# Turning the modulation of a second norm in two bursts of transposes instead of summing it with one-column matmuls

## The chip, the cores and the metric

The kernel runs on 1 core of one Trainium2 chip. What is measured is the device time of one execution in microseconds (us), from the runs of the same kernel on the chip. Engines: PE is TensorE (PEld its weight loads), DVE is VectorE, ACT is ScalarE, POOL is GpSimd, SP is SyncE, whose queue issues the loads.

## The reference, cut to what matters

Two residual layers on x (256 tokens x 2048). In every layer a vector `mod` of 12,288 numbers, made from one input c by a matrix product, shifts, scales and gates the norms. This case is about the second norm of layer 0, the one before its SwiGLU feed-forward:

```
c_act = silu(c)                                        # (1, 2048)
mod = c_act @ ada_w[layer] + ada_b[layer]              # (1, 6 * 2048)
sh_m, sc_m, g_m, sh_f, sc_f, g_f = split(mod, 6)
...
h = rmsnorm(x, norm_ffn[layer]) * (1 + sc_f) + sh_f
x = x + g_f * ((silu(h @ w_gate) * (h @ w_up)) @ w_down)
```

## The kernel before, in words

**Weights and units.** Every weight matrix streams through as pieces of 128 x 1024 f32 (512 KB). Two pieces are a unit, and the whole program is 388 units (`U_END`). ACT copies each piece to a rounded `whi` (L585), DVE subtracts to get the rest `wlo` (L956), and PE multiplies: a unit is 24 matmuls of 512 columns (L1415 to L1417), 12 for each of the two blocks of 128 tokens, t = 0 first in the units that this case is about. Each engine has its own program in the same order of units, joined by semaphores; nothing is rescheduled later, so each engine takes its instructions as they are written.

**The modulation.** The matrix `ada_w` is 384 tiles of 128 x 1024. DVE multiplies each tile by its silu(c) column and adds it up in `acc` (`ada_op`, L984 for the first tile of a job, L988 for the others), mostly two tiles a unit (`ADA_PACE`). A job (an entry of `ADA`) is one part of `mod`. Shift and scale of the second norm of layer 0 are four jobs of 16 tiles, one for each quarter q of the features: jobs 5 to 8 with q = 0 to 3. When a job is done, `acc` still holds 128 partial sums (one for each partition) for each of 1024 columns: 4 blocks of 128 for the shift, 4 for the scale. `reduce_cols` (L1466 to L1472) sums them over the partitions: 8 matmuls, each with a block of `acc` as the 128 x 128 stationary operand and a column of ones as the moving one, into 8 columns of PSUM bank 7. DVE then adds the bias (`keep_cols`, L1006) and makes the gain `gsc` (`quarter_gain`, L1031). Later jobs of layer 1 are larger and are already done in another way: `turn_cols` (L1474) transposes 4 blocks of `acc` with the identity into the same bank, and `keep_turned` (L1011, L1014) adds along the free axis; each of those jobs takes two such halves, in two neighbouring units.

**The second norm (k = 1).** The feed-forward starts at unit 60 (`U_F0`). Its first 32 units go by quarters of the features: units 60 to 67 need the product h of quarter 0, units 68 to 75 that of quarter 1, units 76 to 83 quarter 2, units 84 to 91 quarter 3. So PE waits at its first matmul of units 68, 76 and 84 for `h_ready` of the quarter's first token block (t = 0), and 12 matmuls later for that of t = 1. `F_TURNS` names the unit in which a quarter is made: 65, 73 and 81 for q = 1, 2, 3. Such a unit goes like this:

- PE, after the unit's 24 matmuls: `norm_turn` transposes 2 x 4 blocks of the normed x (L1506, `xn`), then `reduce_ada` does the job's `reduce_cols` (L1470).
- ACT: copies one piece, evicts the PSUM of the unit (L614) and, from unit 66 on, seeds that of two units later (L620), copies the second piece, and then scales and shifts the eight transposed blocks (`norm_scaled`, L660), which waits for `gsc` and `mod`. After that it norms the next x blocks (L647) and goes on with the next unit.
- DVE: `wlo` of two pieces, `keep_cols` and `quarter_gain`, the unit's `ada_op`s, and only then `norm_lo` for t = 0 and t = 1: a cast (L1057) and a subtraction (L1051) each, which makes h.

The unit of a reduction comes from `ADA_REDUCE`: two units after the job's last tile was given to DVE, and where `halves(j)` asks for more than one, in the units that follow.

Of the kernel before, what the change touches and what calls it, by code (L numbers as in the profile page):

```python
# [10 lines left out]
ALU = mybir.AluOpType  # L11
ACT = mybir.ActivationFunctionType
AX_X = mybir.AxisListType.X
# [32 lines left out]
U_IN, U_OUT, U_F0, U_CI, U_CO, U_F1, U_END = 0, 44, 60, 192, 240, 256, 388  # L46
# [63 lines left out]
def chunk_frames(f, half):  # L110

    at = [{}, {}, {}]
    for i, c in enumerate(half):
# [9 lines left out]
ADA = ([(0, SH_M, q) for q in range(4)] + [(0, G_M, None)]  # L123
       + [(0, SH_F, q) for q in range(4)] + [(0, G_F, None)]
       + [(1, w, None) for w in (SH_M, SH_F, G_M, G_F)])
QUARTERS = 4
QUARTER_OF = {j: (k, q) for k, w in ((0, SH_M), (1, SH_F)) for q in range(4) for j in (ADA.index((0, w, q)),)}
GATES = ((0, G_M), (0, G_F), (1, G_M), (1, G_F))

QUADS = [j for j, (layer, which, n) in enumerate(ADA) if layer and which in (SH_M, SH_F)]  # L130
PAIRS = [j for j, (layer, which, n) in enumerate(ADA) if which in (G_M, G_F)]
STEPS = [4 * KT if j in QUADS else 2 * KT if j in PAIRS else KT for j in range(len(ADA))]
OPS = [(j, k) for j in range(len(ADA)) for k in range(STEPS[j])]
# [9 lines left out]

def halves(j):

    return 1 if j in QUARTER_OF else 4 if j in PAIRS else 2


def cols_done(layer, which, n):
# [43 lines left out]
ADA_REDUCE = {}  # L193
# [2 lines left out]
    free = [v for v in range(u, U_END) if v - 4 not in SCORE_UNIT and v not in BOUNDARY and not (is_row(j) and v - 4 in BOUNDARY)]  # L196
    ADA_REDUCE[j] = tuple(free[:halves(j)])

F_TURNS = {max(ADA_REDUCE[j][0], U_F0 + q + 1): q for j, (k, q) in QUARTER_OF.items() if k and q}
ADA_AT = {u: [(j, n) for j, at in ADA_REDUCE.items() for n, v in enumerate(at) if v == u] for u in range(U_END)}  # L200
REDUCED = [(q, 0) for q in range(QUARTERS)] + [r for u in range(U_END) for r in ADA_AT[u]]
RED_INDEX = {r: n for n, r in enumerate(REDUCED)}
ROWS_BEFORE = {r: sum(is_row(j) for j, n in REDUCED[:i]) for i, r in enumerate(REDUCED)}
COLS_BEFORE = {r: i - ROWS_BEFORE[r] for i, r in enumerate(REDUCED)}
# [43 lines left out]
def reduced_by(u):  # L248

    done = [is_row(j) for v in range(u + 1) for j, n in ADA_AT[v]]  # L250
    return sum(done), len(done) - sum(done)


def heads_by(u):
# [8 lines left out]
def mod_column(layer, which, n):  # L263
    return 6 * KT * layer + KT * which + n


def decoder_kernel(nc, x_in, c_col, pos, ada_w, ada_b, g_mix, g_ffn, w_in, sgu_w, sgu_b, w_out,
                   conv_in, conv_w, conv_out, ff_gate, ff_up, ff_down, g_fin, freq_in, ident_in, pair_in, bias_in,
                   mask_in, out):
    with ExitStack() as ctx:  # L270
# [57 lines left out]
        mod = sb("mod", [P, 12 * KT])  # L328
        adab = sb("adab", [P, 12 * KT])
# [623 lines left out]
        def _(ve):  # L953
# [54 lines left out]
            def keep_turned(j, n):  # L1008

                ve.wait_ge(red_done, RED_INDEX[j, n] + 1)  # L1010
                nc.vector.tensor_reduce(csum[:, :], ps[:, ADA_BANK, :].rearrange("p (m r) -> p m r", m=16), AX_X, ALU.add)\  # L1011
                    .then_inc(cols_summed, 1)
                ve.wait_ge(cols_summed, COLS_BEFORE[j, n] - len(QUARTER_OF) + 1)
                nc.vector.tensor_tensor(quad_columns(mod, j, n), csum[:, :].rearrange("p (m q) -> p q m", m=4),  # L1014
                                        quad_columns(adab, j, n), ALU.add)\
                    .then_inc(mod_done, 1)
                ve.wait_ge(mod_done, COLS_BEFORE[j, n] + 1)

            def keep_mod(u):
                for j, n in ADA_AT[u]:  # L1020
                    if j in QUARTER_OF:
                        keep_cols(j)
                        quarter_gain(j)
                    elif not is_row(j):
                        keep_turned(j, n)
# [376 lines left out]
        def _(pe):  # L1402
# [91 lines left out]
            def reduce_ada(u):  # L1494
                for j, n in ADA_AT[u]:
                    if heads_by(u):
                        pe.wait_ge(o_ready, min(HEADS, heads_by(u)))
                    if is_row(j):
                        reduce_row(j, n)
                    elif j in QUARTER_OF:  # L1500
                        reduce_cols(j)
                    else:
                        turn_cols(j, n)
# [310 lines left out]
```

## Time and profile before

| | us |
|---|---|
| median of 3 runs | 2254.2 |
| lowest, highest of them | 2254.04, 2255.33 |
| the profiled execution | 2254.79 |
| its span (first to last instruction) | 2253.0 |
| granted TensorE clock, mean | 0.999 |

| engine | busy us | share of the span |
|---|---|---|
| PE | 2212.4 | 98% |
| PEld | 1834.9 | 81% |
| DVE | 1614.3 | 72% |
| ACT | 1153.6 | 51% |
| POOL | 101.6 | 5% |

A row of a timeline gives the start in us from the span's start, the length of the row's work in us, the engine, the line, the operation with out<-in, and how many instructions were merged (x8); in square brackets the time the engine sat idle before it and what ended the wait. PE's starts are exact, and its matmuls overlap: one of 512 columns shows 0.39 us, while the next starts about 0.23 us later. So costs on PE are read from start to start. One fp32 matmul of `reduce_cols` leaves two records, so a reduction shows as x16.

### The profile page before, as it was taken

The page shows a single profiled execution, that of the slowest core. Times are in us where ns is not written, and L with a number is a line of the kernel's source. Part 1 is how long each engine was busy: PE and PEld are TensorE (multiplying, and loading weights), DVE is VectorE, ACT ScalarE, POOL GpSimd, SP SyncE. Part 2 cuts the span into 40 slices and gives each one's busy share as a digit, 9 for nine tenths or more (in the row PEclk, how much of TensorE's full clock was granted, in tenths as well). Part 3 has the DMA queues.
Part 4 walks back from the last instruction along what each step waited for, and adds up shares of the span by engine and source line. Part 5 has one row for each costly group of instructions (what it writes and reads, how often), then busy time and mean ns, then how long its engine had stood idle before and what let it go on. Part 6 is the DMA issues. An engine that isn't in the chain of part 4 may idle for free.

```text
span 2253.0 us, 26591 instructions
## 1 busy us (share of the span) xinstructions
PE 2212.4 (98%) x10069; PEld 1834.9 (81%) x10069; DVE 1614.3 (72%) x1608; ACT 1153.6 (51%) x1533; POOL 101.6 (5%) x71
## 2 busy tenths in 40 slices
PE   4999999999999999999999999999999999999998
PEld 3888888788888888888888888888888888888887
DVE  6888899888887777777778778877555454545455
ACT  5688775687544344444474444556444433344443
POOL 0003201000000100000100000010000010000010
PEclk9999999999999999999999999999999999999999
DMA  9999789799888888888978888877766666666664
GB/s 355 360 368 351 274 281 346 291 359 320 311 313 301 307 310 303 303 296 299 312 238 299 310 301 306 298 256 262 241 208 193 188 191 191 198 184 192 190 191 140
DMA packets 170607, 616.00 MB, mean 273 GB/s; under 512 B 20080, under 2 KB 20464, under 8 KB 170096
## 3 DMA queue, kind: packets, MB, share of 16 engines
q1 hardware_dynamic: 168752, 613.55, 79.5%
q8 instruction: 80, 1.31, 0.2%
q10 hardware_dynamic: 1728, 0.76, 0.1%
q14 instruction: 47, 0.39, 0.0%
HBM read 612.13 MB, written 2.10 MB: 273 GB/s over the span
## 4 chain that ended last, share of the span: by engine, by line
PE 95%; DVE 3%; DMA 1%; issue 1%; ACT 0%; SPq 0%; ACTq 0%; DVEq 0%
PE ps L1415 30%; PE ps L1417 30%; PE ps L1416 30%; PE ps L1506 2%; DVE acc L988 1%; DVE wlo L956 1%; DMA ada<-ada_w 1%; PE ps L1470 1%; PE ps L1491 0%; PE ps L1647 0%; PE ps L1596 0%; DVE tmp L1124 0%; PE ps L1485 0%; PE ps L1646 0%; PE ps L1598 0%
## 5 line engine op out<-in xcount | busy, mean ns | idle before, releaser
L956 DVE TENSOR_TENSOR wlo<-raw,whi 128x1024 fp32r<-128x1024 f32 x776 | 938.5, 1237 | 291.8 <-ACT whi L585 290.2
L585 ACT ACTIVATE whi<-raw 128x1024 fp32r<-128x1024 f32 x776 | 803.8, 1058 | 584.8 <-PE ps L1417 453.0
L1415 PE MATMUL ps<-whi,h 128*128 128x512 f32 x2144 | 841.4, 392 | 3.3 <-DVE h L1051 1.8
L1417 PE MATMUL ps<-whi,h 128*128 128x512 f32 x2144 | 835.2, 390 | 0.0
L1416 PE MATMUL ps<-wlo,h 128*128 128x512 f32 x2144 | 834.4, 389 | 0.0
L988 DVE SCALAR_TENSOR_TENSOR acc<-ada,silu_c,acc 128x1024 f32<-128x1024 f32 x374 | 493.5, 1320 | 20.8 <-DMA ada<-ada_w 8.2
L1415 PEld LDWEIGHTS ps<-whi,h 128*128 128x128 f32 x2144 | 402.5, 188 | 88.6 <-issue 6.0
L1417 PEld LDWEIGHTS ps<-whi,h 128*128 128x128 f32 x2144 | 402.4, 188 | 84.7
L1416 PEld LDWEIGHTS ps<-wlo,h 128*128 128x128 f32 x2144 | 402.7, 188 | 81.5
L1415 PE MATMUL ps<-whi,act 128*128 128x512 f32 x704 | 274.3, 390 | 0.0
L1417 PE MATMUL ps<-whi,act 128*128 128x512 f32 x704 | 273.9, 389 | 0.0
L1416 PE MATMUL ps<-wlo,act 128*128 128x512 f32 x704 | 273.9, 389 | 0.0
L558 POOL TENSOR_TENSOR x<-x,tmp 128x512 f32<-128x512 f32 x40 | 70.1, 1755 | 1902.6 <-DVE tmp L1124 1902.6
L1417 PEld LDWEIGHTS ps<-whi,act 128*128 128x128 f32 x704 | 132.1, 188 | 27.5
L1415 PEld LDWEIGHTS ps<-whi,act 128*128 128x128 f32 x704 | 132.1, 188 | 27.5
L1416 PEld LDWEIGHTS ps<-wlo,act 128*128 128x128 f32 x704 | 132.2, 188 | 27.1
L1415 PE MATMUL ps<-whi,mixed 128*128 128x512 f32 x256 | 100.5, 392 | 0.0
L1417 PE MATMUL ps<-whi,mixed 128*128 128x512 f32 x256 | 99.7, 390 | 0.0
L1416 PE MATMUL ps<-wlo,mixed 128*128 128x512 f32 x256 | 99.6, 389 | 0.0
L1124 DVE TENSOR_TENSOR tmp<-ps,grow 128x512 f32<-128x512 f32 x48 | 32.8, 689 | 91.5 <-PE ps L1417 91.5
L1166 DVE TENSOR_TENSOR prod<-ps,silu 128x512 f32<-128x512 f32 x44 | 30.0, 690 | 76.7 <-PE ps L1417 76.6
L614 ACT ACTIVATE silu<-ps 128x512 f32<-128x512 f32 x44 | 26.2, 599 | 114.1 <-PE ps L1417 114.1
(134 smaller groups left out, 932.5 us busy)
## 6 DMA issues: line engine op xcount, KB each, us to landing
ada<-ada_w SPq DMA_DIRECT2D x384, 512.0 KB, 6.4
raw<-ff_gate SPq DMA_DIRECT2D x176, 512.0 KB, 4.6
raw<-ff_up SPq DMA_DIRECT2D x176, 512.0 KB, 4.4
raw<-ff_down SPq DMA_DIRECT2D x176, 512.0 KB, 4.3
raw<-conv_in SPq DMA_DIRECT2D x96, 512.0 KB, 4.5
raw<-w_in SPq DMA_DIRECT2D x88, 512.0 KB, 5.3
raw<-w_out SPq DMA_DIRECT2D x32, 512.0 KB, 5.1
raw<-conv_out SPq DMA_DIRECT2D x32, 512.0 KB, 5.1
```

The costliest lines, as they stand in the source:

```text
L558: nc.gpsimd.tensor_tensor(xs, xs, tmp[:, r % 2, :], ALU.add).then_inc(x_pool, 1)
L585: nc.scalar.activation(whi[v % HIGH][:, :, :], raw[:, v % RAW], ACT.Copy).then_inc(hi_ready, 1)
L614: nc.scalar.activation(dst, ps[:, acc_bank(g, t), :], func).then_inc(acc_free[acc_bank(g, t)], 1)
L956: nc.vector.tensor_tensor(wlo[:, v % RAW], raw[:, v % RAW], whi[v % HIGH][:, :, :].bitcast(F32), ALU.subtract).then_inc(lo_ready, 1)
L988: nc.vector.scalar_tensor_tensor(out=to, in0=src, scalar=c, in1=to, op0=ALU.mult, op1=ALU.add)\
L1124: nc.vector.tensor_tensor(tmp[:, r % 2, :], ps[:, acc_bank(g, t), :], grow[:, COLS * n:COLS * n + COLS], ALU.mult).then_inc(acc_free[acc_b ...
L1166: nc.vector.tensor_tensor(prod[:, t, :], ps[:, acc_bank(g, t), :], silu[:, t, :], ALU.mult).then_inc(acc_free[acc_bank(g, t)], 1)
L1415: nc.tensor.matmul(to, high, whi[v % HIGH][:, k, :], start=begin, stop=False, skip_group_check=on)
L1416: nc.tensor.matmul(to, high, wlo[:, v % RAW, k, :], start=False, stop=False, skip_group_check=on)
L1417: ins = nc.tensor.matmul(to, low, whi[v % HIGH][:, k, :], start=False, stop=end, skip_group_check=on)
L1470: ins = nc.tensor.matmul(ps[:, ADA_BANK, COLS - 8 + n:COLS - 7 + n], sums[:, P * n:P * n + P], ones_r[:, 0:1].bitcast(F32), start=True, st ...
L1506: return nc.tensor.transpose(to, src, ident[:, :])
```

## The change

Jobs 6, 7 and 8 (q = 1, 2, 3; `TURNED`) are reduced as the larger jobs are: `halves(j)` is 2 for them, the first half (the 4 blocks of the shift) in units 65, 73 and 81, the second half (the 4 blocks of the scale) in units 66, 74 and 82. PE turns 4 blocks in each; DVE (`keep_half`) reduces 512 columns of PSUM to 4 and adds the bias, and after the second half makes the gain. Job 5 (q = 0) and the four jobs of the first norm stay as they were. `F_TURNS` now takes the unit of the last half, so `norm_turn`, `norm_scaled` and `norm_lo` of the three quarters move from units 65, 73, 81 to units 66, 74, 82.

```diff
+TURNED = [j for j, (k, q) in QUARTER_OF.items() if k and q]
 def halves(j):
-    return 1 if j in QUARTER_OF else 4 if j in PAIRS else 2
+    return 2 if j in TURNED else 1 if j in QUARTER_OF else 4 if j in PAIRS else 2
...
-F_TURNS = {max(ADA_REDUCE[j][0], U_F0 + q + 1): q for j, (k, q) in QUARTER_OF.items() if k and q}
+F_TURNS = {max(ADA_REDUCE[j][-1], U_F0 + q + 1): q for j, (k, q) in QUARTER_OF.items() if k and q}
...
+def turned_sums(j, n):
+    at = [r for r in REDUCED if r[0] in TURNED or r[0] in QUADS]
+    return at.index((j, n)) + 1
...
+            def keep_half(j, n):
+                ve.wait_ge(red_done, RED_INDEX[j, n] + 1)
+                nc.vector.tensor_reduce(csum[:, 0:4], ps[:, ADA_BANK, :].rearrange("p (m r) -> p m r", m=4), AX_X, ALU.add)\
+                    .then_inc(cols_summed, 1)
+                ve.wait_ge(cols_summed, turned_sums(j, n))
+                layer, which, q = ADA[j]
+                col = mod_column(layer, which + n, 4 * q)
+                nc.vector.tensor_tensor(mod[:, col:col + 4], csum[:, 0:4], adab[:, col:col + 4], ALU.add).then_inc(mod_done, 1)
+                ve.wait_ge(mod_done, COLS_BEFORE[j, n] + 1)
 
             def keep_mod(u):
                 for j, n in ADA_AT[u]:
-                    if j in QUARTER_OF:
+                    if j in TURNED:
+                        keep_half(j, n)
+                        if n:
+                            quarter_gain(j)
+                    elif j in QUARTER_OF:
                         keep_cols(j)
                         quarter_gain(j)
...
-                    elif j in QUARTER_OF:
+                    elif j in QUARTER_OF and j not in TURNED:
                         reduce_cols(j)
                     else:
                         turn_cols(j, n)
```

PE's order around unit 73, quarter 2, before: the last matmul of unit 73, the transposes of the normed x, the reduction, and the first matmuls of unit 74.

```order
L1415 MATMUL ps<-whi,h 128x512
L1416 MATMUL ps<-wlo,h 128x512
L1417 MATMUL ps<-whi,h 128x512
L1506 MATMUL ps<-ident,xn 128x128 x8
L1470 MATMUL ps<-ones_r,acc 128x1 x8
L1415 MATMUL ps<-whi,h 128x512
L1416 MATMUL ps<-wlo,h 128x512
L1417 MATMUL ps<-whi,h 128x512
```

PE after, first the end of unit 73 with the first burst (L1528 is the `turn` helper, L1437 to L1439 the unit's matmuls):

```order
L1437 MATMUL ps<-whi,h 128x512
L1438 MATMUL ps<-wlo,h 128x512
L1439 MATMUL ps<-whi,h 128x512
L1528 MATMUL ps<-ident,acc 128x128 x4
L1437 MATMUL ps<-whi,h 128x512
L1438 MATMUL ps<-wlo,h 128x512
L1439 MATMUL ps<-whi,h 128x512
```

And PE after at the end of unit 74, with the transposes of x and the second burst:

```order
L1437 MATMUL ps<-whi,h 128x512
L1438 MATMUL ps<-wlo,h 128x512
L1439 MATMUL ps<-whi,h 128x512
L1528 MATMUL ps<-ident,xn 128x128 x8
L1528 MATMUL ps<-ident,acc 128x128 x4
L1437 MATMUL ps<-whi,h 128x512
L1438 MATMUL ps<-wlo,h 128x512
L1439 MATMUL ps<-whi,h 128x512
```

The eight one-column matmuls are gone, and the transposes of x stand one unit (24 matmuls) later, at the end of unit 74.

DVE's order from unit 73 to the first piece of unit 74, before:

```order
L956 TENSOR_TENSOR wlo<-raw,whi 128x1024 x2
L1006 TENSOR_TENSOR mod<-ps,adab 128x2x4
L1031 SCALAR_TENSOR_TENSOR gsc<-mod,gain 128x4
L988 SCALAR_TENSOR_TENSOR acc<-ada,silu_c,acc 128x1024 x2
L1057 CAST h<-hf 128x4x128
L1051 TENSOR_TENSOR h<-hf,h 128x4x128
L1057 CAST h<-hf 128x4x128
L1051 TENSOR_TENSOR h<-hf,h 128x4x128
L956 TENSOR_TENSOR wlo<-raw,whi 128x1024 x2
```

DVE after, units 73 and 74 (L963 is `lo_piece`, L995 `ada_op`, L1079 and L1073 `norm_lo`):

```order
L963 TENSOR_TENSOR wlo<-raw,whi 128x1024 x2
L1029 TENSOR_REDUCE csum<-ps 128x4
L1034 TENSOR_TENSOR mod<-csum,adab 128x4
L995 SCALAR_TENSOR_TENSOR acc<-ada,silu_c,acc 128x1024 x2
L963 TENSOR_TENSOR wlo<-raw,whi 128x1024 x2
L1029 TENSOR_REDUCE csum<-ps 128x4
L1034 TENSOR_TENSOR mod<-csum,adab 128x4
L1053 SCALAR_TENSOR_TENSOR gsc<-mod,gain 128x4
L995 SCALAR_TENSOR_TENSOR acc<-ada,silu_c,acc 128x1024 x2
L1079 CAST h<-hf 128x4x128
L1073 TENSOR_TENSOR h<-hf,h 128x4x128
```

The gain, and with it the cast and the subtraction that make h, stand one unit later, and each half has a reduction over PSUM before its bias.

## Rows read from the trace of the kernel before

**Rows 1.** The page: busy time by engine, then TensorE's clock by slice.

```profile
PE 2212.4 (98%) x10069; PEld 1834.9 (81%) x10069; DVE 1614.3 (72%) x1608; ACT 1153.6 (51%) x1533; POOL 101.6 (5%) x71
...
PEclk9999999999999999999999999999999999999999
```

**Rows 2.** Waits of PE from 400 to 600 us: total, times, longest.

```profile
PE ps L1506 <- ACT xn L647: 0.8, 1, 0.8
PE ps L1415 <- DVE h L1051: 0.3, 1, 0.3
PE ps L1415 <- issue: 0.3, 1, 0.3
```

**Rows 3.** Timeline of PE, 480 to 510 us: units 73, 74 and 75 (quarter 2).

```profile
483.66 0.39 PE L1415 MATMUL ps<-whi,h 128*128 128x512 f32 x1
...
489.11 1.04 PE L1506 MATMUL ps<-ident,xn 128*128 128x128 f32 x8
489.98 1.84 PE L1470 MATMUL ps<-ones_r,acc 128*128 128x1 f32 x16
491.69 0.48 PE L1415 MATMUL ps<-whi,h 128*128 128x512 f32 x1
...
497.25 0.39 PE L1415 MATMUL ps<-whi,h 128*128 128x512 f32 x1
...
502.69 0.39 PE L1415 MATMUL ps<-whi,h 128*128 128x512 f32 x1
```

**Rows 4.** Timeline of PE at 966 us: one burst of `turn_cols` and the unit behind it.

```profile
966.06 0.60 PE L1506 MATMUL ps<-ident,acc 128*128 128x128 f32 x4
966.41 0.48 PE L1415 MATMUL ps<-whi,h 128*128 128x512 f32 x1
...
971.99 0.60 PE L1506 MATMUL ps<-ident,acc 128*128 128x128 f32 x4
```

**Rows 5.** Views of lines L1506 and L1470 (whole run): count, duration ns min/median/max.

```profile
L1506 PE MATMUL ps<-ident,acc x16: 270/272/273, 966.1 to 1292.9; 128*128 128x128 f32 x16
...
L1470 PE MATMUL ps<-ones_r,acc x128: 164/250/250, 36.1 to 537.8; 128*128 128x1 f32 x128
```

**Rows 6.** Timeline of DVE, 480 to 510 us: the same quarter as rows 3.

```profile
491.61 1.23 DVE L956 TENSOR_TENSOR wlo<-raw,whi 128x1024 fp32r<-128x1024 f32 x1 [1.03 <-ACT whi L585]
492.75 0.16 DVE L1006 TENSOR_TENSOR mod<-ps,adab 128x8 f32<-128x8 f32 x1
492.94 0.16 DVE L1031 SCALAR_TENSOR_TENSOR gsc<-mod,gain 128x4 f32<-128x4 f32 x1
493.02 2.67 DVE L988 SCALAR_TENSOR_TENSOR acc<-ada,silu_c,acc 128x1024 f32<-128x1024 f32 x2
495.61 0.42 DVE L1057 CAST h<-hf 128x512 fp32r<-128x512 f32 x1
496.07 0.69 DVE L1051 TENSOR_TENSOR h<-hf,h 128x512 fp32r<-128x512 f32 x1
```

**Rows 7.** Timeline of DVE at 966 us: `keep_turned` behind the burst of rows 4.

```profile
966.69 0.69 DVE L1011 TENSOR_REDUCE csum<-ps 128x16 f32<-128x512 f32 x1 [1.51 <-PE ps L1506]
967.42 0.18 DVE L1014 TENSOR_TENSOR mod<-csum,adab 128x16 f32<-128x16 f32 x1
967.63 1.28 DVE L988 SCALAR_TENSOR_TENSOR acc<-ada,silu_c,acc 128x1024 f32<-128x1024 f32 x1
```

**Rows 8.** Timeline of all engines at 405.3 to 407.1 us: how PE resumes after a wait.

```profile
405.87 0.72 ACT L647 ACTIVATE xn<-x,rstd 128x512 f32<-128x512 f32 x1 [0.23 <-DVE rstd L1048]
...
406.65 0.66 PE L1506 MATMUL ps<-ident,xn 128*128 128x128 f32 x4 [0.82 <-ACT xn L647]
```

**Rows 9.** Timeline of ACT, 480 to 510 us: the same quarter.

```profile
490.54 1.04 ACT L585 ACTIVATE whi<-raw 128x1024 fp32r<-128x1024 f32 x1
493.19 2.90 ACT L660 ACTIVATE hf<-ps,mod,gsc 128x128 f32<-128x128 f32 x8 [1.61 <-DVE gsc L1031]
```

More of the change, by code:

```diff
@@ L1012, in keep_turned @@
                     .then_inc(cols_summed, 1)
-                ve.wait_ge(cols_summed, COLS_BEFORE[j, n] - len(QUARTER_OF) + 1)
+                ve.wait_ge(cols_summed, turned_sums(j, n))
                 nc.vector.tensor_tensor(quad_columns(mod, j, n), csum[:, :].rearrange("p (m q) -> p q m", m=4),
@@ L1017, in keep_turned @@
                 ve.wait_ge(mod_done, COLS_BEFORE[j, n] + 1)
+            def keep_half(j, n):
+                ve.wait_ge(red_done, RED_INDEX[j, n] + 1)
+                nc.vector.tensor_reduce(csum[:, 0:4], ps[:, ADA_BANK, :].rearrange("p (m r) -> p m r", m=4), AX_X, ALU.add)\
+                    .then_inc(cols_summed, 1)
+                ve.wait_ge(cols_summed, turned_sums(j, n))
+                layer, which, q = ADA[j]
+                col = mod_column(layer, which + n, 4 * q)
+                nc.vector.tensor_tensor(mod[:, col:col + 4], csum[:, 0:4], adab[:, col:col + 4], ALU.add).then_inc(mod_done, 1)
+                ve.wait_ge(mod_done, COLS_BEFORE[j, n] + 1)
             def keep_mod(u):
                 for j, n in ADA_AT[u]:
-                    if j in QUARTER_OF:
+                    if j in TURNED:
[3 more added lines that the diff above has]
+                    elif j in QUARTER_OF:
                         keep_cols(j)
```

## The prediction, made before the changed kernel was run

> **What bounds the kernel now.** I read the page first: PE is busy 98% of the span at the full clock [rows 1], every other engine well under that. So a microsecond taken from PE's stream counts, and so does each that PE has to wait, and nothing else does. Then the list of PE's waits around the feed-forward's start (400 to 600 us, where all the touched code runs): three entries, 1.4 us together, all of them at the norm near 406 to 416 us and none for the three quarters that the change touches [rows 2]. PE runs through units 65 to 92 without a stop. Then the timelines of PE, DVE and ACT around one of the three quarters, q = 2 at 489 us, to see what each engine does in a row and how far ahead of PE the product h is.
>
> Call E the moment at which the quarter's transposes of x start. Before, E = 489.11 [rows 3]. Relative to it: h of t = 0 is finished by DVE at 496.07 + 0.69 = 496.76, that is E + 7.65 [rows 6]. It is wanted at unit 76. Unit 74 starts at 491.69, unit 75 at 497.25, unit 76 at 502.69, that is E + 13.58 [rows 3]. So h is 5.9 us early. **That is the cover which the move by one unit uses up**, since a unit of 24 matmuls is 5.44 us (502.69 - 497.25, and the same from 483.66 to 489.11 but for a hundredth) [rows 3].
>
> **The change, part by part.**
>
> *PE's work for the reduction.* Before, the eight transposes of x take 489.98 - 489.11 = 0.87 us and the reduction 491.69 - 489.98 = 1.71; the unit behind them takes 497.25 - 491.69 = 5.56 instead of 5.44, so the return to matmuls costs 0.12. Together 2.70 [rows 3]. After, a burst of four transposes of acc exists in the trace in the same form: 966.06 to 971.99 holds one burst and one unit, 5.93 us, so a burst costs 0.49 with its return [rows 4]. The first burst stands alone behind unit 65, 73 or 81: 0.49. The second stands behind the transposes of x and shares the return: 0.87 + 0.49 = 1.36. Together 1.85. PE saves 2.70 - 1.85 = 0.85 us a quarter, 2.6 us in three.
>
> *What a transpose costs.* Eight of them follow each other in 0.87 us, 0.109 each, though the length of one is given as 0.27 us [rows 3, 5]. The Trainium skill ("TensorE: Matmul & The Clock Gate", Part 4: PE-mode transpose) states about 275 ns for a 128 x 128 transpose in a kernel. By that as a price, 24 transposes would cost 6.6 us and the change would lose 1.1 us on PE instead of winning 2.6. Here a burst of four lets the next matmul start 0.35 us after its own start (966.06 to 966.41), so the spacing decides and not the length [rows 4].
>
> *DVE's work.* keep_cols becomes, for each half, a reduce of 128 x 512 and a small add: 967.42 - 966.69 = 0.73 and 967.63 - 967.42 = 0.21 [rows 7], in place of one add of 492.94 - 492.75 = 0.19 [rows 6]. The first half puts 0.94 us into unit 65, 73 or 81. The second puts 0.75 more than before between the last `wlo` of the unit and the gain.
>
> Does the first half make DVE late for the second? In quarter 2: DVE would be through the first half at 492.75 + 0.94 = 493.69, through two ada tiles (493.02 to 495.61, 2.59 us) at 496.28 and through the first piece of unit 74 (1.14 us from start to next start) at 497.42 [rows 6]. The second piece waits for ACT's copy, which ends 490.54 + 1.04 - 489.11 = 2.47 us after the unit's matmuls on PE [rows 9]. These end at 489.11 + 0.49 + 5.44 = 495.04, so the copy ends at 497.51. DVE is free 0.09 us before. So it is hidden, but with nothing to spare. In quarter 3 unit 81 has one ada tile fewer to follow, and in quarter 1 ACT has no seeds yet, so DVE is ahead by more there.
>
> *The move of the norm by one unit.* Now E is the end of unit 66, 74 or 82. The chain there is as before: ACT's copy ends at E + 2.47, DVE's second `wlo` starts at 491.61 - 489.11 = E + 2.50, and the reduce can start at E + 3.64, where keep_cols did; the second burst is long done by then (E + 1.36). The 0.75 us comes on top. ACT's scaling of the eight blocks starts that much later too, at E + 4.83 instead of E + 4.08, and its first four blocks are out 1.45 us later at E + 6.28 (half of the 2.90) [rows 9]. DVE meanwhile does the two ada tiles which the program puts before the cast, until 495.61 - 489.11 + 0.75 = E + 7.25. So **DVE is last, not ACT**: cast and subtraction end at E + 7.65 + 0.75 = E + 8.40 [rows 6]. Quarter 3 had one ada tile at unit 81 and has two at unit 82, so it comes out like quarter 2; quarter 1 has seeds at unit 66 as quarter 2 has at 74, so it does too.
>
> PE gets to unit 68, 76 or 84 after x transposes and burst with their return (1.36) and one unit (5.44), at E + 6.80. It then waits for h of t = 0: 8.40 - 6.80 = 1.60, and 0.06 until PE moves again (ACT ends at 405.87 + 0.72 = 406.59, PE starts at 406.65) [rows 8]. A restart has slow first matmuls, for which I take the 0.12 of the return above. That is 1.78 us a quarter. h of t = 1 is 1.06 us behind that of t = 0 (a cast and a subtraction from start to next start) and is wanted 12 matmuls or 2.72 us later, so it costs nothing.
>
> Bounds of this wait. From below: if the ada tiles were not in the way, ACT would be last: E + 6.28 plus cast and subtraction 1.15 is E + 7.43, a wait of 0.63. That is not the written order, so I do not take it, but it bounds the lower end. From above: if DVE enters the second half late by the whole first half (0.94), the wait is 2.72.
>
> *What comes behind the wait.* ACT, after the scaling, goes on 0.75 us later with the pieces of unit 69, 77 or 85; but PE is 1.78 us later as well, so the lead of the pieces does not fall. The loads are issued by SP when pieces are used up; PE's wait delays use and issue alike. I take nothing for either.
>
> **Sum.** A quarter: -0.85 + 1.78 = +0.93 us. Three quarters: +2.8 us. Against the profiled execution, 2254.79 (its span 2253.0 and 1.8 around it), this is 2257.6. That execution was 0.6 above the median of the three runs, so against the median it is 2254.2 + 2.8 = **2257.0**, or 0.12% more. About 0.2%, 4.5 us, is what a measurement of this kernel can tell from no change, so my word for it is "same", on the slow side.
>
> **The rivals.**
>
> *A. h is in time, and only PE's saving shows.* For it: h was 5.9 us early, and the norm moved by 5.44. Against it: PE itself is 1.34 us quicker through the two places behind E (1.36 instead of 2.70), and the reduce adds 0.75, which turns +0.5 into a wait. It gives 2254.2 - 2.6 = 2251.6.
>
> *B. Part of the wait.* If ACT and not DVE set the end, 0.63 + 0.18 a quarter against 0.85 saved: nothing. 2254.1. It needs DVE to skip the ada tiles, which it can't in order.
>
> *C. DVE comes late into the second half, slower than before.* One place: between the first half's reduce and the second `wlo` of unit 66, 74 or 82 DVE has 0.09 us to spare by quarter 2. Every tenth by which a row runs longer there, or DVE was behind before, goes into h and so into PE's wait. It decides from 0.55 us more a quarter (4.5 us in all less the 2.8, over three); at its full price, 0.94 us a quarter, it gives 2257.0 + 2.8 = 2259.8. For it: DVE is the fullest engine but PE here, and load and arithmetic all share this stretch. Against it: the rows before and after show DVE idle for ACT in each unit (1.03 in front of the `wlo` at 491.61) [rows 6], and two quarters have more room.
>
> *D. A transpose of acc costs its row's length.* Then the bursts cost 24 x 0.16 = 3.9 us more, and as PE would come later to the wait by about half of it, 2259. Against it are rows 4, the same instruction on the same tile.
>
> **How the numbers follow.** The forecast (a wait of 1.3 to 2.2 us in each quarter, 2255.6 to 2258.3) has 0.68. C has 0.15, A 0.07, B 0.06, D 0.02; 0.02 is for what I do not see. The range holds the forecast, B and C: 2254.0 to 2260.0. Slower by over 0.2% (above 2258.7) is C's upper half, D, and the forecast's edge: 0.14. Faster by over 0.2% would need 2249.7, which not even A reaches: 0.01. Same: 0.85.
>
> **What would show it right or wrong.** In the profile after: PE's list of waits must have a new entry, L1437 waiting for DVE's h (L1073), three times, 1.6 to 1.7 us each and nearly equal; the records of L1470's kind fall from 128 to 80, the transposes of acc rise from 16 to 40 [rows 5]; from the first burst to the next matmul 0.35 us; the reduce rows 0.69 us, six more. DVE's order must show the cast directly behind two ada tiles without a wait for ACT. If PE's waits are missing, A holds, and if they are over 2.2 us, C holds, to be seen in a DVE that starts the second `wlo` later than 2.5 us after E. If there is a wait for `wlo` in unit 69, 77 or 85, the last part of my chain is wrong.

## The result, and the profile of the changed kernel

The changed kernel takes **2257.67 us** (median of 21 runs, 2256.71 to 2260.01), the kernel before 2254.24 (21 runs, 2253.43 to 2255.33). The ratio is 1.0016 with a 95% interval of 1.001 to 1.0022: slower by 3.4 us, within the 0.2% called "same". The forecast was 2257.0 in a range of 2254.0 to 2260.0.

The profiled execution of the changed kernel took 2257.04 us, its span is 2255.3. Line numbers of this kernel: L1437 to L1439 are the feed-forward's matmuls, L1528 is `turn`, L1492 `reduce_cols`, L1029 and L1034 `keep_half`, L1053 the gain, L995 an ada tile, L963 `wlo`, L1079 and L1073 the cast and the subtraction of `norm_lo`.

The page, busy time by engine and the clock by slice (compare [rows 1]):

```profile
PE 2209.8 (98%) x10045; PEld 1831.6 (81%) x10045; DVE 1618.6 (72%) x1617; ACT 1153.8 (51%) x1533; POOL 101.8 (5%) x71
...
PEclk9999999999999999999999999999999999999999
```

PE has 2.6 us less work and the program is still longer. The list of PE's waits from 450 to 560 us, where before there was none [rows 2], tells where it went (total, times, longest):

```profile
PE ps L1437 <- issue: 5.2, 3, 2.0
```

The views of lines L1528 and L1492 (count, duration in ns, shape), to set beside [rows 5]:

```profile
L1528 PE MATMUL ps<-ident,acc x40: 270/272/273, 441.8 to 1295.2; 128*128 128x128 f32 x40
...
L1492 PE MATMUL ps<-ones_r,acc x80: 164/250/250, 35.0 to 378.4; 128*128 128x1 f32 x80
```

PE's timeline around quarter 2, as in [rows 3] (start, duration, line, tiles, count, idle before); then the wait of quarter 3:

```profile
489.00 0.60 PE L1528 MATMUL ps<-ident,acc 128*128 128x128 f32 x4
...
494.91 1.03 PE L1528 MATMUL ps<-ident,xn 128*128 128x128 f32 x8
495.78 0.60 PE L1528 MATMUL ps<-ident,acc 128*128 128x128 f32 x4
496.14 0.48 PE L1437 MATMUL ps<-whi,h 128*128 128x512 f32 x1
...
503.49 0.47 PE L1437 MATMUL ps<-whi,h 128*128 128x512 f32 x1 [1.61 <-issue]
...
509.03 0.39 PE L1437 MATMUL ps<-whi,h 128*128 128x512 f32 x1
```

```profile
551.09 0.47 PE L1437 MATMUL ps<-whi,h 128*128 128x512 f32 x1 [1.98 <-issue]
```

Units 73 (first burst), 74 (transposes of x, second burst) and 75 follow without a gap, then unit 76 starts late. The profile puts the wait down to "issue", that is, to no other engine, and not to DVE's h by name as the prediction had it. DVE's timeline of the same quarter shows for whom PE waits (compare [rows 6]):

```profile
498.56 0.69 DVE L1029 TENSOR_REDUCE csum<-ps 128x4 f32<-128x512 f32 x1
499.28 0.16 DVE L1034 TENSOR_TENSOR mod<-csum,adab 128x4 f32<-128x4 f32 x1
499.55 0.16 DVE L1053 SCALAR_TENSOR_TENSOR gsc<-mod,gain 128x4 f32<-128x4 f32 x1
499.65 2.67 DVE L995 SCALAR_TENSOR_TENSOR acc<-ada,silu_c,acc 128x1024 f32<-128x1024 f32 x2
502.24 0.42 DVE L1079 CAST h<-hf 128x512 fp32r<-128x512 f32 x1
502.70 0.69 DVE L1073 TENSOR_TENSOR h<-hf,h 128x512 fp32r<-128x512 f32 x1
```

The subtraction ends at 502.70 + 0.69 = 503.39 and PE moves at 503.49. ACT is not last: its eight scalings start at 499.80 and the next kind of work on ACT at 502.55, in the timeline of ACT:

```profile
499.80 2.91 ACT L667 ACTIVATE hf<-ps,mod,gsc 128x128 f32<-128x128 f32 x8 [2.42 <-DVE gsc L1053]
502.55 0.76 ACT L654 ACTIVATE xn<-x,rstd 128x512 f32<-128x512 f32 x1
```

**The three quarters as stages.** From the end of unit 65 to that of unit 73, of unit 81, and to the first transposes of the product, the kernel before has 46.25, 46.23 and 35.37 us (442.86 to 570.71, 127.85 in all), the changed one 47.24, 47.24 and 36.72 (441.76 to 572.96, 131.20). So each quarter adds 0.99, 1.01 and 1.35, **3.35 us together**. This profiled execution came 1.10 us earlier to unit 65 than that of before, out of the start-up that the diff does not touch, so the spans differ by 2.3 only. From the first transposes of the product to the end both take the same, 1682.3 us, so the whole difference lies in the stage and in the start-up. The stage is compared below, since it has no start-up in it.

### The profile page after: what moved, and what is told of

The parts are those of the page before. It is cut to its first block, busy times and chain, and to the rows that moved or that the text cites. A ratio compares the mean times of both kernels' runs of the same rounds, so it can differ in the third digit from the quotient of the medians.

```text
span 2255.3 us, 26561 instructions
## 1 busy us (share of the span) xinstructions
PE 2209.8 (98%) x10045; PEld 1831.6 (81%) x10045; DVE 1618.6 (72%) x1617; ACT 1153.8 (51%) x1533; POOL 101.8 (5%) x71
## 4 chain that ended last, share of the span: by engine, by line
PE 94%; DVE 3%; DMA 1%; issue 1%; ACT 0%; ACTq 0%; DVEq 0%
PE ps L1437 30%; PE ps L1439 30%; PE ps L1438 30%; PE ps L1528 2%; DVE acc L995 1%; DVE wlo L963 1%; DMA sgub<-sgu_b 1%; PE ps L1513 0%; PE ps L1492 0%; PE ps L1669 0%; ACTq L818 0%; PE ps L1618 0%; DVE tmp L1146 0%; PE ps L1507 0%; PE ps L1668 0%
## 5 line engine op out<-in xcount | busy, mean ns | idle before, releaser
L963 DVE TENSOR_TENSOR wlo<-raw,whi 128x1024 fp32r<-128x1024 f32 x776 | 938.5, 1238 | 288.6 <-ACT whi L592 286.7
L1437 PE MATMUL ps<-whi,h 128*128 128x512 f32 x2144 | 841.9, 393 | 8.5 <-issue 6.0
L1439 PE MATMUL ps<-whi,h 128*128 128x512 f32 x2144 | 835.3, 390 | 0.0
L995 DVE SCALAR_TENSOR_TENSOR acc<-ada,silu_c,acc 128x1024 f32<-128x1024 f32 x374 | 493.7, 1320 | 21.3 <-DMA ada<-ada_w 7.8
L1437 PEld LDWEIGHTS ps<-whi,h 128*128 128x128 f32 x2144 | 402.6, 188 | 95.0 <-issue 12.4
L1439 PEld LDWEIGHTS ps<-whi,h 128*128 128x128 f32 x2144 | 402.5, 188 | 84.4
L1437 PE MATMUL ps<-whi,act 128*128 128x512 f32 x704 | 274.3, 390 | 0.0
L1439 PE MATMUL ps<-whi,act 128*128 128x512 f32 x704 | 273.9, 389 | 0.0
L1439 PEld LDWEIGHTS ps<-whi,act 128*128 128x128 f32 x704 | 132.2, 188 | 27.4
L1437 PEld LDWEIGHTS ps<-whi,act 128*128 128x128 f32 x704 | 132.2, 188 | 27.2
L1437 PE MATMUL ps<-whi,mixed 128*128 128x512 f32 x256 | 100.5, 392 | 0.0
L1439 PE MATMUL ps<-whi,mixed 128*128 128x512 f32 x256 | 99.7, 390 | 0.0
```

Source lines behind the costliest of these rows:

```text
L963: nc.vector.tensor_tensor(wlo[:, v % RAW], raw[:, v % RAW], whi[v % HIGH][:, :, :].bitcast(F32), ALU.subtract).then_inc(lo_ready, 1)
L995: nc.vector.scalar_tensor_tensor(out=to, in0=src, scalar=c, in1=to, op0=ALU.mult, op1=ALU.add)\
L1437: nc.tensor.matmul(to, high, whi[v % HIGH][:, k, :], start=begin, stop=False, skip_group_check=on)
L1439: ins = nc.tensor.matmul(to, low, whi[v % HIGH][:, k, :], start=False, stop=end, skip_group_check=on)
```

## The experiments

All comparisons with "before" are with runs of it on the same chip; its median was 2254.33 us for `repeat_after`, `move_alone`, `early_halves` and `lo_before_ada`, 2254.65 for `reduce_twice`, `move_two`, `fill_wait` and `two_banks_copy_first`, 2254.4 for `fill_wait_again`, `after_third`, `two_banks` and `before_copy_first`. The sections below follow this order, except that `two_banks_copy_first` comes behind `after_third`.

### The changed kernel again

No edit.

> The changed kernel once more, beside the others on the same chip. Theory W (PE waits for h three times, 1.6 to 2.0 us each, and its own work is 0.85 us less a quarter): 2.6 to 3.5 us over the kernel before, with a wait in front of units 68, 76 and 84. Theory K (part of the executions is about 3 us longer because TensorE's clock falls during those waits): times that fall in two groups some 3 us apart, the longer ones with a mean granted clock of 0.998 instead of 0.999.

2257.74 us (2257.24 to 2260.64, 11 runs), ratio 1.0017 (1.0008 to 1.0025). Two of the eleven, 2259.89 and 2260.64, have a mean clock of 0.998, the other nine lie from 2257.24 to 2258.49, as theory K had it. The stage is 47.27, 47.24 and 36.72. The result stands, and so does the third quarter's larger share.

### The norm moved by one unit, nothing else

```diff
 def halves(j):
-    return 2 if j in TURNED else 1 if j in QUARTER_OF else 4 if j in PAIRS else 2
+    return 1 if j in QUARTER_OF else 4 if j in PAIRS else 2
 ...
-    u = next(u for u in range(U_END) if ada_to(u) > LAST_OP[j]) + 2
+    u = next(u for u in range(U_END) if ada_to(u) > LAST_OP[j]) + (3 if j in TURNED else 2)
```

with `reduce_cols` and `keep_cols` for all quarters as before, but at units 66, 74 and 82.

> The one-column matmuls of before, but the reduction and the norm of the three quarters one unit later (66, 74, 82). Theory W: h is ready 7.65 us after E, PE gets to the unit that wants it at 2.70 + 5.44 = 8.14 after E, so no wait or one of some tenths in quarter 3, where two tiles of the modulation stand ahead of the cast instead of one: within 0.5 us of the kernel before. Rival (the later place of the norm is what costs, whatever the reduction): 2.5 us or more over before.

2254.31 us (2253.48 to 2255.36, 11 runs), ratio 1.0000 (0.9991 to 1.0009). PE has no wait from 430 to 560 us, and the stage from unit 65 to the product is 127.85 as before. **The move costs nothing alone.** PE's transposes of x and DVE's subtraction that makes h, in quarter 1:

```profile
447.94 1.03 PE L1524 MATMUL ps<-ident,xn 128*128 128x128 f32 x8
```

```profile
454.90 0.69 DVE L1069 TENSOR_TENSOR h<-hf,h 128x512 fp32r<-128x512 f32 x1
```

h is ready at 455.59, E + 7.65, and PE wants it at E + 8.14: 0.49 us of the cover are left. The wait comes from what the new reduction adds to the move: PE is 1.34 us quicker through the quarter's bursts behind E, and h is 0.83 later (E + 8.48). 1.34 + 0.83 - 0.49 is 1.68, and h is 503.39 - 501.72 = 1.67 late in quarter 2 of the changed kernel.

### Both halves one unit earlier

```diff
-    u = next(u for u in range(U_END) if ada_to(u) > LAST_OP[j]) + 2
+    u = next(u for u in range(U_END) if ada_to(u) > LAST_OP[j]) + (1 if j in TURNED else 2)
```

The bursts then stand behind units 64 and 65 (72 and 73, 80 and 81), the norm at 65, 73 and 81 as before.

> Both halves of the three jobs are reduced one unit earlier (64 and 65, 72 and 73, 80 and 81), so that the norm stays in units 65, 73 and 81 as before. Theory W: PE's saving of 0.85 us a quarter is left and no wait: 2.6 us under the kernel before, about 2251.6, no spread beyond that of before. Rival (the bursts save nothing on PE, or VectorE's two reductions cost time by themselves): at or above the kernel before.

2254.98 us (2254.44 to 2256.22, 11 runs), ratio 1.0003 (0.9994 to 1.0012): the wait for h is gone, the gain is not there either. PE's waits, 400 to 600 us, and PE's timeline at 483 us:

```profile
PE ps L1528 <- issue: 1.6, 2, 0.8
...
PE ps L1437 <- DVE wlo L963: 0.4, 2, 0.3
```

```profile
483.45 0.63 PE L1528 MATMUL ps<-ident,acc 128*128 128x128 f32 x4 [0.82 <-issue]
```

DVE's timeline at the same place:

```profile
480.68 2.67 DVE L995 SCALAR_TENSOR_TENSOR acc<-ada,silu_c,acc 128x1024 f32<-128x1024 f32 x2
483.27 1.22 DVE L963 TENSOR_TENSOR wlo<-raw,whi 128x1024 fp32r<-128x1024 f32 x1
```

The burst needs the job's last ada tile, which DVE finishes at 480.68 + 2.67 = 483.35. Idle time here begins at the end of a record of 0.39 us whose successor usually starts 0.23 behind it, so 0.82 of idle is 0.98 of delay: 2.0 us in two quarters, 0.25 in front of the first quarter's burst, and, by the same reckoning, 0.8 for `wlo` in units 68 and 76. That is 3.0 us against the 2.6 which PE's shorter work had given; the median is 0.65 over before. The expected 2.6 us under before did not come, since I had overlooked that the tiles are only just done. Why `wlo` is late was not tested here; `two_banks` below waits for it in the same two units.

### The cast ahead of the ada tiles

```diff
-                            ada_ops(u + n)
                             if u + n in F_TURNS:
                                 norm_lo(1, 2 * F_TURNS[u + n])
                                 norm_lo(1, 2 * F_TURNS[u + n] + 1)
+                            ada_ops(u + n)
```

> The changed kernel, but in units 66, 74 and 82 VectorE casts and subtracts h before the two tiles of the modulation instead of after them. Theory W with VectorE last: now ScalarE is last, its first four blocks are out 6.34 us after E, h at 7.5, PE waits 0.7 to 0.9 us instead of 1.6 to 2.0: 2.5 us under the changed kernel, level with the kernel before within 0.5 us. Rival (ScalarE's scaling was what came last already): no difference from the changed kernel.

2255.31 us (2254.85 to 2256.08, 11 runs), ratio 1.0004 (0.9995 to 1.0013). PE's waits, 450 to 560 us, and DVE's timeline in quarter 3:

```profile
PE ps L1437 <- issue: 2.1, 3, 0.7
```

```profile
546.20 0.16 DVE L1053 SCALAR_TENSOR_TENSOR gsc<-mod,gain 128x4 f32<-128x4 f32 x1
547.98 0.43 DVE L1079 CAST h<-hf 128x512 fp32r<-128x512 f32 x1 [1.62 <-ACT hf L667]
```

Now the cast waits for ACT, so the wait that is left (listed as 0.71, 0.71, 0.72, which is 0.87 of delay; the lower bound of the prediction was 0.63) is that of ACT's chain. In the changed kernel as it is, **the two ada tiles in front of the cast are last**, and they make 0.9 us of the wait in quarters 1 and 2 and 1.3 in quarter 3. The time is 2.4 us under the changed kernel, as expected, but 0.98 over before and not within 0.5; the stage is 128.40, 0.55 over before.

### The second half's reduce done twice

```diff
+                if n:
+                    nc.vector.tensor_reduce(csum[:, 4:8], ps[:, ADA_BANK, :].rearrange("p (m r) -> p m r", m=4), AX_X, ALU.add)
                 nc.vector.tensor_reduce(csum[:, 0:4], ...
```

> The changed kernel, with VectorE's reduction of the second half done twice (the first result goes to four columns that nobody reads). Theory W with VectorE last: each wait grows by the 0.70 us of a reduction: 2.1 us over the changed kernel, 5 to 5.5 over before. Rival (VectorE has slack there): as the changed kernel. Theory K: with waits of 2.3 us and more the share of executions with a mean clock of 0.998 grows.

2260.25 us (2259.42 to 2261.33, 10 runs), ratio 1.0024 (1.0015 to 1.0033). One of the three equal waits (line numbers shifted by two):

```profile
457.10 0.47 PE L1439 MATMUL ps<-whi,h 128*128 128x512 f32 x1 [2.22 <-issue]
457.41 0.39 PE L1440 MATMUL ps<-wlo,h 128*128 128x512 f32 x1
457.64 0.40 PE L1441 MATMUL ps<-whi,h 128*128 128x512 f32 x1
457.87 0.49 PE L1439 MATMUL ps<-whi,h 128*128 128x512 f32 x1
458.16 0.63 PE L1440 MATMUL ps<-wlo,h 128*128 128x512 f32 x1
```

The waits are 2.22, 2.22 and 2.22 instead of 1.62, 1.61 and 1.98: a second reduce puts its 0.60 into the wait in full in two quarters and 0.24 in the third, where 0.29 us of idle time of DVE went away. So in those two every tenth of a microsecond of DVE between the second `wlo` and h is one of the program. The stage is 134.35 us, 3.15 over the changed kernel: 1.50 by the reduce, where 2.1 was expected, and 1.65 by what the last two rows show, a longer fifth matmul. The clock had fallen (below). The median is 5.6 us over before, expected were 5 to 5.5. The share of executions with a mean clock of 0.998 did not grow as theory K had it: two of ten (2260.42 and 2261.33). The median of the other eight, 2260.13, is some 0.6 us above what 3.35 + 1.50 over before gives; that was not explained.

### The norm moved by two units

```diff
-F_TURNS = {max(ADA_REDUCE[j][-1], U_F0 + q + 1): q for ...
+F_TURNS = {max(ADA_REDUCE[j][-1], U_F0 + q + 1) + 1: q for ...
```

> The changed kernel with the norm of the three quarters one unit later still (67, 75, 83), the bursts where they are. Theory W: h is 5.44 us later against PE, so each wait is 7 us instead of 1.6 to 2.0: 16.3 us over the changed kernel, 19 to 20 over before. Theory K: the profile shows the granted clock below 1.00 in or right behind the waits, and the time is some us more than that. Rival to W (part of the change's loss is not this wait): the growth differs from 16.3 at full clock.

2277.67 us (2277.29 to 2278.18, 4 runs), ratio 1.0102 (1.0088 to 1.0116). The waits are 6.47, 6.49 and 5.44. The first is 4.85 longer than 1.62 and not 5.44, since the gain is long there by then and h follows its transposes after 7.40 us and not 8.48. The third is only 3.46 longer: unit 83 has one ada tile in front of the cast instead of two. The program is 20.0 us over the changed kernel and 23.0 over before (expected 19 to 20). The waits grew by 13.2 and not by 16.3, so the expectation was wrong on their size. From the first burst to the next the stage grew by 6.71 (53.95 against 47.24), 1.9 more than the wait; in quarters 2 and 3 it grew by 2.2 and 2.8 more. About 0.12 of each can be the second burst's own return, the rest goes with the clock. PE's timeline at the first wait, and a table by stretch (width, then busy time of PE, its weight loads, DVE, ACT and POOL with counts, granted clock, DMA share, GB/s):

```profile
462.30 0.77 PE L1437 MATMUL ps<-whi,h 128*128 128x512 f32 x1 [6.47 <-issue]
462.86 0.63 PE L1438 MATMUL ps<-wlo,h 128*128 128x512 f32 x1
463.29 0.63 PE L1439 MATMUL ps<-whi,h 128*128 128x512 f32 x1
```

```profile
454.00:461.00 7.00, 1.83 (x13) 1.38 (x11) 6.79 (x6) 5.92 (x13) 0.00 (x0) 0.89 0.98 393
461.00:466.00 5.00, 3.70 (x9) 2.96 (x10) 3.33 (x6) 1.21 (x2) 0.00 (x0) 0.50 0.12 49
466.00:471.00 5.00, 5.00 (x23) 4.12 (x22) 0.00 (x0) 2.23 (x4) 0.00 (x0) 0.98 0.22 70
```

The clock fell inside the wait (0.89 on the mean of 454 to 461, where PE is idle from 456 on). Behind the wait PE runs at the lower of its two levels (0.50 of full speed, 1.2 GHz), a matmul every 0.43 us instead of 0.23, and is back at 2.4 GHz some 4 us after it moves; in quarters 2 and 3 that takes 4.6 and 6.0 us. The fall costs a little under half of this time.

### The waits filled with idle matmuls

```diff
                             elif n > 1:
+                                if k and not n % 8:
+                                    pe.wait_ge(mod_done, cols_done(0, SH_F, k))
+                                    for _ in range(7):
+                                        nc.tensor.matmul(ps[:, ADA_BANK, :]..., ones_r[:, :], ones_r..., start=True, stop=True)
                                 unit(u0 + n, G_F0 + n, 0, 1, h, ...
```

Seven matmuls on ones, whose result is not used, stand in front of units 68, 76 and 84, where PE would wait. They wait for the quarter's `mod`, which is there before PE comes.

> The changed kernel with 7 matmuls of ones put on TensorE in front of units 68, 76 and 84 (0.23 us each, 1.6 us), where it waits for h; their result goes to PSUM bank 7 and is used by nobody. Theory W: they fall into the wait, so no time is added: 2.5 to 3.5 us over the kernel before, as the changed kernel. Theory K (the executions that are 3 us longer come from the clock falling in the wait): the times stay within about 1.2 us of their lowest and none shows a mean clock of 0.998. Rival to K (the longer executions have another cause, such as the loads): as many of them as in the changed kernel, 9 of 32.

That text says that nine of 32 executions of the changed kernel had the lower clock; the count at that time was 7 of 32 (granted clock 0.998 on the mean). Measured: 2257.93 us (2256.56 to 2258.73, 11 runs), ratio 1.0014 (1.0005 to 1.0022), and no execution at 0.998. PE's timeline:

```profile
454.84 1.75 PE L1569 MATMUL ps<-ones_r 128*128 128x512 f32 x7
456.61 0.47 PE L1437 MATMUL ps<-whi,h 128*128 128x512 f32 x1
```

PE is busy through the wait in quarters 1 and 2 and idle for 0.4 us in quarter 3, and the program is as long as without the filling: the stage is 131.21 us against 131.20. So the waits themselves, not the clock, are the main cost. The times spread over 2.2 us and not over the 1.2 expected, as those of the kernel before do (2.1).

> The kernel that fills TensorE's waits with 7 idle matmuls, once more. Theory K: again no execution with a mean clock of 0.998 and a spread like that of before. Rival: one or more of eleven at 0.998, about 3 us above the lowest.

2257.68 us (2256.92 to 2258.66, 11 runs), ratio 1.0015 (1.0006 to 1.0023), again none at 0.998.

### The changed kernel a third time

> The changed kernel once more, on the chip of the kernel with filled waits. Theory K: again some of the executions (2 or 3 of 11, by 7 of 32 so far) at a mean clock of 0.998 and 2 to 3 us above the others, the others 2.6 to 3.5 us over before. Rival: none here, or as many as with filled waits.

2258.29 us (2256.99 to 2260.95, 11 runs), ratio 1.002 (1.0011 to 1.0029); five of the eleven at 0.998, and these are the five from 2260.30 up. The profiled execution (2260.67) was one of them. Its timeline of PE and its stretches at the third wait:

```profile
553.15 0.47 PE L1437 MATMUL ps<-whi,h 128*128 128x512 f32 x1 [1.97 <-issue]
553.45 0.44 PE L1438 MATMUL ps<-wlo,h 128*128 128x512 f32 x1
553.69 0.63 PE L1439 MATMUL ps<-whi,h 128*128 128x512 f32 x1
554.12 0.63 PE L1437 MATMUL ps<-whi,h 128*128 128x512 f32 x1
```

```profile
550.00:553.00 3.00, 1.18 (x6) 0.64 (x4) 2.86 (x5) 3.00 (x8) 0.00 (x0) 1.00 0.74 217
553.00:556.00 3.00, 2.85 (x8) 2.32 (x9) 2.21 (x4) 2.82 (x5) 0.00 (x0) 0.61 0.89 284
556.00:560.00 4.00, 4.00 (x17) 3.23 (x16) 3.56 (x3) 3.14 (x4) 0.00 (x0) 0.86 0.46 179
```

The third stage is 38.32 us instead of 36.72: the fall cost 1.60. In the profiled execution with the doubled reduce it cost 49.51 - 47.86 = 1.65. The executions at 0.998 lie some 2.5 us above the others, of which one fall explains 1.6; this one also came to unit 65 some 2 us later (443.78) than the profiled executions above (441.76, 442.15). The two together are its 3.6 us over the first profiled execution (2257.04). Why it came later stays unexplained.

### All eight transposes in one place, in two banks

```diff
+            def turn_both(j):
+                sums = ready_sums(j, 0)
+                q = QUARTER_OF[j][1]
+                scaled(pe, 1, 2 * q - 1)
+                for m in range(8):
+                    ins = turn(ps[:, (ADA_BANK, spare_bank(q))[m // 4], P * (m % 4):P * (m % 4) + P], sums[:, P * m:P * m + P])
+                ins.then_inc(red_done, 1)
 ...
-                nc.vector.tensor_reduce(csum[:, 0:4], ps[:, ADA_BANK, :]...
-                nc.vector.tensor_tensor(mod[:, col:col + 4], csum[:, 0:4], adab[:, col:col + 4], ALU.add).then_inc(mod_done, 1)
+                for w, bank in enumerate((ADA_BANK, spare_bank(QUARTER_OF[j][1]))):
+                    nc.vector.tensor_reduce(csum[:, 4 * w:4 * w + 4], ps[:, bank, :]...
+                nc.vector.tensor_tensor(columns_of(mod, j), csum[:, 0:8]..., columns_of(adab, j), ALU.add)
 ...
-                            hi_next(u + n, 0)
+                            if u + n - 1 not in F_TURNS:
+                                hi_next(u + n, 0)
 ...
                             if u + n in F_TURNS:
                                 q = F_TURNS[u + n]
+                                hi_next(u + n + 1, 0)
                                 for i in (2 * q, 2 * q + 1):
                                     norm_scaled(1, i, 0, SH_F)
```

The eight transposes of acc go behind those of x, four into the ada bank and four into a PSUM bank (`spare_bank`) that the quarter does not use then, so no half has to come a unit earlier and the norm stays at units 65, 73 and 81. The diff is cut: it leaves out, among others, two waits of PE for `mod_done` ahead of later transposes. The last two pieces of the diff put ACT's first copy for the next unit ahead of the eight scalings.

> All 8 blocks of a quarter are turned at once, behind units 65, 73 and 81 where the one-column matmuls stood, 4 into bank 7 and 4 into the bank that the norm's transposes leave free; VectorE reduces the two banks and adds the bias in one step. The norm stays in those units, and ScalarE copies the next unit's first piece before it scales instead of after. Theory W: PE's 8 + 8 transposes cost 1.86 us with their return instead of 2.70, h is about 3.5 us early, the pieces are not late either: 0.84 us a quarter, 2.5 us under the kernel before. Rival (VectorE's two reductions, 1.46 us in one unit, make the pieces of units 66 and 67 late): PE waits for wlo, and the gain is lost.

**2252.09 us** (2251.54 to 2252.49, 11 runs), ratio 0.9989 (0.998 to 0.9998): 2.56 us under before and 5.6 under the changed kernel. Its slowest execution is faster than the fastest of the kernel before (2253.79). PE has no wait from 430 to 560 us, and the stage is 125.02, that is 2.83 less than before. PE's and DVE's timelines in quarter 1:

```profile
442.52 1.03 PE L1543 MATMUL ps<-ident,xn 128*128 128x128 f32 x8
443.40 1.04 PE L1543 MATMUL ps<-ident,acc 128*128 128x128 f32 x8
444.19 0.48 PE L1442 MATMUL ps<-whi,h 128*128 128x512 f32 x1
```

```profile
445.44 1.28 DVE L1036 TENSOR_REDUCE csum<-ps 128x4 f32<-128x512 f32 x2
446.76 0.17 DVE L1039 TENSOR_TENSOR mod<-csum,adab 128x8 f32<-128x8 f32 x1
```

Sixteen transposes take 444.19 - 442.52 = 1.67, where eight and `reduce_cols` took 2.58 [rows 3]; one return less is paid than with two bursts. DVE's part is longer than ever (1.28), yet h of t = 0 is ready at 450.88, 4.3 us before unit 68 starts (455.17). Which of the two parts of the edit does it, the next two runs tell.

> The kernel with 8 transposes at once into two banks, but ScalarE copies the next unit's first piece after the scaling, as before. Theory P (the gain needs the copy first, because VectorE's 1.46 us of reductions delay the gain, the scaling and so the copies): the second wlo of the next unit comes out at about 14.4 us after E where PE wants it at 14.1, so waits of about 0.3 us for wlo and a restart in each quarter: 1.2 to 1.6 us under the kernel before instead of 2.5. Rival (there is still room in front of the pieces): 2.5 us under it.

Without the last two pieces: 2253.55 us (2252.68 to 2254.62, 11 runs), ratio 0.9997 (0.9988 to 1.0006), 0.85 under before, which the interval does not tell from nothing; the stage is 126.57, 1.28 under before (expected 1.2 to 1.6). PE's waits, 430 to 560 us:

```profile
PE ps L1440 <- DVE wlo L967: 0.8, 2, 0.5
```

DVE's longer part delays the gain, ACT's scalings start later, and so do the copies that are queued behind them, for which `wlo` waits: PE stops inside units 68 and 76, and not in the third quarter. ACT's timelines of this kernel and, behind it, of the one with the copy first:

```profile
454.62 2.00 ACT L596 ACTIVATE whi<-raw 128x1024 fp32r<-128x1024 f32 x2
```

```profile
453.74 1.99 ACT L596 ACTIVATE whi<-raw 128x1024 fp32r<-128x1024 f32 x2
```

> The kernel before, with the copy of the next unit's first piece put ahead of ScalarE's scaling and nothing else. Theory P and W: TensorE waits for nothing in these units, so nothing changes: within 0.3 us of before. Rival (the copy first is a gain by itself, and part of the 2.6 us of the two-bank kernel is its): 0.5 us or more under before.

The last two pieces alone on the kernel before: 2254.94 us (2253.88 to 2255.9, 11 runs), ratio 1.0002 (0.9993 to 1.001), stage 127.85 as in before. So the transposes bring the gain, and the order of ACT keeps it from being given back.

## Why the prediction was right

The mechanism and its sum held. Point by point:

- **PE's saving, 0.85 a quarter.** From 489.00 to 494.91 a burst and a unit take 5.91, from [rows 4] 5.93 was forecast. From 494.91 to 496.14 the transposes of x and the second burst take 1.23, and the return 0.14 (unit 75 takes 501.72 - 496.14 = 5.58) makes 1.37 (1.36 forecast). The saving has a plain reason in the rows: the reduction's 16 records follow each other every 0.107 us (1.71 for 16) and the transposes every 0.109, and a block leaves two records in the one form and one in the other. With `two_banks_copy_first` a like saving, 0.91 to 0.96, came through in each of the three stages.
- **The move costs nothing alone, the sum does.** `move_alone` shows the first half. Unit 76 would have started at 501.49 + 0.23 = 501.72, 6.81 us behind E (6.80 forecast).
- **DVE's chain.** The reduce started at E + 3.65 (3.64 forecast), it took 0.69, as [rows 7]. h was ready at E + 8.48 instead of 8.40. The term that was mis-sized: between the add and the gain stand 0.27 us from start to start, not the 0.21 that the row behind `keep_turned` suggested, and the first ada tile followed that much later.
- **DVE last, not ACT.** `lo_before_ada` exchanges the two, and `reduce_twice` lengthens the wait by what DVE gets more.
- **The wait.** Against unit 76's own place PE is 503.49 - 501.72 = 1.77 late (1.66 forecast: 0.08 from h, 0.04 from the resume, which took 0.10 and not 0.06). The list gives 1.61 for it, since it counts from the end of a record of 0.39, 0.16 late; that this falls into the forecast 1.6 to 1.7 is partly luck. The slow first matmuls cost 0.10 (509.03 - 503.49 is 5.54 instead of 5.44), 0.12 forecast. A quarter: -0.85 + 1.77 + 0.10 = 1.02, and 0.99 and 1.01 were measured in two of them, 0.93 forecast. The range of 2255.6 to 2258.3 that the prediction gives for waits of 1.3 to 2.2 us leaves these slow matmuls out; with them it is 2255.9 to 2258.6.
- **Quarter 3.** I had it like the others. It is 0.35 longer: DVE sits idle for 0.29 in front of the first ada tile behind the gain, in each of the changed kernel's profiled executions, with 0.46 from start to start where the other quarters have 0.10:

```profile
546.79 0.16 DVE L1053 SCALAR_TENSOR_TENSOR gsc<-mod,gain 128x4 f32<-128x4 f32 x1
547.25 2.68 DVE L995 SCALAR_TENSOR_TENSOR acc<-ada,silu_c,acc 128x1024 f32<-128x1024 f32 x2 [0.29 <-issue]
```

  The tiles it works on were issued by 531.37 and land in 4 to 15 us, the usual one in 6; no other engine is named. It is also there in `move_two`, at the same place in the order 15 us later, and not in `move_alone` or `reduce_twice`. Its cause stays open.
- **Nothing behind the wait.** No wait for `wlo` in units 69, 77 and 85 appears, as forecast.
- **What the sum lacked.** The clock. I took it as full throughout. In 12 of the changed kernel's 43 executions the mean is 0.998 and the time 2259.4 to 2261.0, in the other 31 it is 2256.7 to 2258.6. Without the five of the first 21 that series' median would be 2257.3 and not 2257.67. So this term moves the median by about 0.35 us. The stage itself is 0.55 over the forecast (3.35 against 2.8), most of it quarter 3. Together they are 0.9 and the measurement is 0.67 above the forecast; the difference is within what such medians vary by.

The rivals. A (h in time, 2251.6) fell with the three waits; its time was right for a kernel in which h is in time (2252.09 with two banks). B (ACT last, 2254.1) is the case that `lo_before_ada` makes, at 2255.31; in the kernel as it is ACT was not last. C (DVE late into the second half, 2259.8) fell: the second `wlo` was not late, it started at 497.41, E + 2.50, and the reduce 3.65 behind E. D (a transpose costs its row's length) fell with the bursts: the row says 0.27, the spacing is 0.109 as before. The rule of the Trainium skill ("TensorE: Matmul & The Clock Gate", Part 4: PE-mode transpose), some 275 ns for each, is the length of the record here and not the price in a burst; by an estimate from it sixteen transposes would have cost 4.4 us, and they took 1.67. The 1.1 us that the prediction worked out from that price leaves out the returns of the bursts, 0.12 each and two a quarter.

## What to carry to other kernels

A cheaper form of a step on the bounding engine is worth its saving only if what it feeds is not on that engine's path a little later: here 0.85 us a quarter was saved and 1.87 paid, because the cheaper form was put a unit later with a longer tail on another engine. Before splitting such a step in two to fit one buffer, look for a second buffer that is free at that moment; both parts then fit in the old place. Measure cover from both sides: the consumer comes sooner by what it saves, and the producer later by what it adds.

## What the runs showed of the hardware

The granted clock can fall to its lower level at short waits of TensorE too, and does not each time. In the waits of 5.4 to 6.5 us it fell in the profiled execution each time, before PE moved again. At 1.6 to 2.2 us it fell in some executions only: by the mean clock in 12 of 43 of the changed kernel and 2 of 10 with the doubled reduce. In the two of them that were profiled it fell within 1 us after PE had moved. It fell in none of 22 with the waits filled, and in none of the executions of the kernels whose waits there are 0.8 us or less (the kernel before, `move_alone`, `early_halves`, `lo_before_ada`, the two kernels with two banks, `before_copy_first`). In the rows above the slow matmuls (0.63 instead of 0.39) begin with the second to fifth behind the wait. A fall at a short wait cost 1.60 and 1.65 us, one in a long wait some 1.7 to 2.7. What decides in which executions it happens was not found.
